# Expert weights in transfers of 2 MB into two neighbouring ring slots, signalled once

## What was changed

Tiles come in pairs: one transfer of 2 MB fills slots `s` and `s + 1` (`s` even), is issued when the later of the two slots is free, and adds 16 once, to the semaphore of the even slot. ScalarE waits for that semaphore for both tiles. The layout in the slots and the order of the tiles are as before. The transfer of the small down bias, which stood between tiles 10 and 11, now stands behind both; that of the gate and up bias, which stood between tiles 0 and 1, stands behind both too.

```diff
--- before.py
+++ after.py
@@ -441,7 +441,8 @@
 
         def landed(eng, e, n):
 
-            s, again = slot_of(e, n), n // SLOTS
+            s = slot_of(e, n) // 2 * 2
+            again = n // SLOTS
             used_by_mixer = USES if s < SLOTS_MIX else 0
             if isinstance(e, int) and e == 0:
                 eng.wait_ge(w_in[s], 16 * (used_by_mixer + again + 1))
@@ -458,7 +459,7 @@
             body(None)
 
         def experts_sync(sp_):
-            def load(e, n):
+            def free(e, n):
 
                 if isinstance(e, int) and e == 0:
                     if n >= SLOTS:
@@ -473,11 +474,18 @@
                     sp_.wait_ge(w_lo, at(0, n + GU - SLOTS) + 1)
                 else:
                     sp_.wait_ge(w_lo, at(e - 1, n + SLOTS) + 1)
-                slot = ring[:, slot_of(e, n), :]
+
+            def load(e, n):
+
+                s_ = slot_of(e, n)
+                free(e, n + 1)
+                slots = ring[:, s_:s_ + 2, :]
                 if n < GU:
-                    sp_.dma_start(slot, gate_up(e, n)).then_inc(w_in[slot_of(e, n)], 16)
+                    sp_.dma_start(slots, a["w_gate_up"][0][e, n * P:(n + 2) * P, :].rearrange("(s p) n -> p s n", p=P)).then_inc(w_in[s_], 16)
                 else:
-                    sp_.dma_start(slot.rearrange("p (k n) -> p k n", k=2), down_tile(e - 1, n - GU)).then_inc(w_in[slot_of(e, n)], 16)
+                    m = n - GU
+                    sp_.dma_start(slots.rearrange("p s (k n) -> p (s k) n", k=2),
+                                  a["w_down"][0][e - 1, m * 2 * P:(m + 2) * 2 * P, :].rearrange("(k p) n -> p k n", p=P)).then_inc(w_in[s_], 16)
 
             def load_gu_bias(e, done):
                 for n in range(4):
@@ -489,21 +497,22 @@
 
             def body(e):
                 if e is None:
-                    for m in range(DN):
-                        sp_.wait_ge(w_lo, at(E - 1, m + SLOTS) + 1)
-                        sp_.dma_start(ring[:, m, :].rearrange("p (k n) -> p k n", k=2), down_tile(E - 1, m)).then_inc(w_in[m], 16)
+                    for m in range(0, DN, 2):
+                        sp_.wait_ge(w_lo, at(E - 1, m + 1 + SLOTS) + 1)
+                        sp_.dma_start(ring[:, m:m + 2, :].rearrange("p s (k n) -> p (s k) n", k=2),
+                                      a["w_down"][0][E - 1, m * 2 * P:(m + 2) * 2 * P, :].rearrange("(k p) n -> p k n", p=P)).then_inc(w_in[m], 16)
                     sp_.wait_ge(e_used, (E - 1) * PER + GU - DN + 1)
                     load_dn_bias(E - 1, bdn_in)
                     return
                 if isinstance(e, int) and e == 0:
-                    for n in (*range(GU - SLOTS, SLOTS), *range(GU - SLOTS)):
+                    for n in (*range(GU - SLOTS, SLOTS, 2), *range(0, GU - SLOTS, 2)):
                         load(0, n)
                     sp_.wait_ge(parts_out, 32)
                     load_gu_bias(0, bgu_in)
-                    for n in range(SLOTS, GU):
+                    for n in range(SLOTS, GU, 2):
                         load(0, n)
                     return
-                for n in range(PER):
+                for n in range(0, PER, 2):
                     load(e, n)
                     if n == 0:
                         sp_.wait_ge(e_used, 1 if isinstance(e, int) and e == 1 else e * PER - (DN - 1) - PER)
```

## The program it belongs to

```python
# x: (1, 512, 1024); w_gate_up: (1, 32, 1024, 2048); w_down: (1, 32, 1024, 1024)
x = x + merged @ w_o[l]                      # the mixers' part
hf = rms_norm(x, ffn_norm_g[l])
logits = (h @ w_router + b_router)
top_val, top_idx = lax.top_k(logits, 4)
gate = jax.nn.softmax(top_val, axis=-1)
def expert_block(args):                      # xb: rows of one expert e
    xb, e = args
    gu = xb @ w_gate_up[e] + b_gate_up[e]
    g, lin = jnp.split(gu, 2, axis=-1)
    g = jnp.minimum(g, 7.0)
    lin = jnp.clip(lin, -7.0, 7.0)
    act = g * jax.nn.sigmoid(1.702 * g) * (lin + 1.0)
    return act @ w_down[e] + b_down[e]
x = x + (sum of the 4 experts' rows, weighted by gate)
```

## Where the time went without the edit

| what | before |
|---|---|
| median of three runs | 1758.2 us |
| the profiled execution: its own time / its span | 1753.43 us / 1751.2 us |
| busy, of the span: PE / DVE / ACT | 96% / 75% / 61% |
| granted TensorE clock, mean | 0.98 |
| 1000 to 1300 us: PE / DVE / ACT busy | 300.00 / 273.16 / 222.96 us |
| 1000 to 1300 us: share of the DMA engines, rate | 1.01, 381 GB/s |
| GB/s in the slices from 700 us to 1700 us | 364 to 390 |
| one expert on the chain of waits (gate and up bias L702 at 666.26 us and again at 701.32 us) | 35.06 us |
| landing of gate and up tiles between 500 and 700 us, median | 5.0 us |

### One profiled run, no edit

One profiled execution on the slowest core, in us unless ns is written; L12 is line 12 of the kernel. 1 busy time (PEld: TensorE's weight loads), 2 busy tenths in 40 slices (PEclk: granted clock), 3 DMA queues, 4 the chain that ended last, 5 costly groups with the idle time before them and its releaser, 6 DMA issues.

```text
span 1751.2 us, 22623 instructions
## 1 busy us (share of the span) xinstructions
PE 1685.0 (96%) x7846; PEld 1359.2 (78%) x7846; DVE 1320.8 (75%) x1022; ACT 1075.1 (61%) x965; POOL 204.2 (12%) x190
## 2 busy tenths in 40 slices
PE   6999999999999699999999999999999999999995
PEld 5768777668887678888888888888888888888884
DVE  5773544344444679899989998999899989998993
ACT  6553235462234366777777777777777777777772
POOL 3300000000000101211121112111211121112110
PEclk9999999999999699999999999999999999999998
DMA  7323121103233689999999999999999999999993
GB/s 262 110 72 106 63 72 49 48 25 120 97 130 136 230 305 345 370 369 389 380 373 370 380 388 374 364 389 386 376 364 382 390 378 368 384 386 373 368 387 110
DMA packets 104872, 480.35 MB, mean 274 GB/s; under 512 B 10320, under 2 KB 10912, under 8 KB 72032
## 3 DMA queue, kind: packets, MB, share of 16 engines
q1 hardware_dynamic: 94864, 450.46, 67.5%
q0 software_dynamic: 8704, 24.75, 6.2%
q10 hardware_dynamic: 1264, 4.59, 0.7%
HBM read 466.58 MB, written 19.86 MB: 278 GB/s over the span
## 4 chain that ended last, share of the span: by engine, by line
PE 93%; DVE 2%; ACT 2%; issue 1%; DMA 0%; POOL 0%; POOLq 0%; ACTq 0%; DVEq 0%
PE ps L719 40%; PE ps L1231 22%; PE ps L740 20%; PE ps L1298 1%; PE ps L689 1%; PE ps L1311 1%; PE ps L696 1%; PE ps L1322 1%; PE ps L707 1%; PE ps L648 1%; PE ps L702 1%; PE ps L1242 1%; PE ps L1282 0%; DMA xg<-hf_scratch,now 0%; PE ps L1263 0%
## 5 line engine op out<-in xcount | busy, mean ns | idle before, releaser
L802 DVE TENSOR_TENSOR el<-ring,eh 128x2048 fp32r<-128x2048 f32 x384 | 860.2, 2284 | 101.9 <-ACT eh L547 101.9
L547 ACT ACTIVATE eh<-ring 128x2048 fp32r<-128x2048 f32 x384 | 728.7, 1917 | 160.8 <-PE ps L719 110.8
L719 PE MATMUL ps<-eh,xh 128*128 128x512 f32 x1024 | 280.0, 396 | 3.3 <-DVE xl L862 3.3
L719 PE MATMUL ps<-eh,xl 128*128 128x512 f32 x1024 | 275.5, 391 | 0.0
L719 PE MATMUL ps<-el,xh 128*128 128x512 f32 x1024 | 275.4, 391 | 0.0
L719 PEld LDWEIGHTS ps<-eh,xh 128*128 128x128 f32 x1024 | 191.3, 189 | 49.1 <-DVE el L802 5.9
L719 PEld LDWEIGHTS ps<-el,xh 128*128 128x128 f32 x1024 | 193.4, 189 | 40.5
L719 PEld LDWEIGHTS ps<-eh,xl 128*128 128x128 f32 x1024 | 193.4, 189 | 40.3
L1378 DVE TENSOR_TENSOR wl<-ring,wh 128x2048 fp32r<-128x2048 f32 x40 | 92.9, 2324 | 90.6 <-ACT wh L1080 90.6
L740 PE MATMUL ps<-eh,ah 128*128 128x512 f32 x512 | 161.2, 396 | 0.0
L740 PE MATMUL ps<-eh,al 128*128 128x512 f32 x512 | 158.2, 390 | 0.0
(11 more groups left out here) (261 smaller groups left out, 1816.5 us busy)
## 6 DMA issues: line engine op xcount, KB each, us to landing
ring<-in_w_gate_up_dram SPq DMA_DIRECT2D x256, 1024.0 KB, 9.2
ring<-in_w_down_dram SPq DMA_DIRECT2D x128, 1024.0 KB, 8.7
ring<-in_w_in_dram SPq DMA_DIRECT2D x26, 1024.0 KB, 5.1
ring<-in_w_mem_kv_dram SPq DMA_DIRECT2D x4, 1024.0 KB, 7.2
ring<-in_w_o_dram SPq DMA_DIRECT2D x4, 1024.0 KB, 5.0
xm<-in_x_dram SPq DMA_DIRECT2D x4, 512.0 KB, 10.8
ring<-in_w_br_sb_dram SPq DMA_DIRECT2D x2, 1024.0 KB, 5.1
ring<-in_w_br_conv_dram SPq DMA_DIRECT2D x2, 1024.0 KB, 5.3
```

The costliest lines, as they stand in the source:

```text
L547: act.activation(eh[:, n % BUFS, :], ring[:, slot_of(e, n), :], ACT.Copy).then_inc(w_hi, 1)
L719: mm = pe.matmul(ps[:, n, :], x_[:, k, :], w_[:, k % BUFS, 512 * n:512 * n + 512], start=False, stop=(k == GU - 1 and z_ == 2))
L802: dve.tensor_tensor(el[:, n % BUFS, :], ring[:, slot_of(e, n), :], eh[:, n % BUFS, :].bitcast(F32), ALU.subtract).then_inc(w_lo, 1)
```

## Expected

The prediction took TensorE to bound the expert stage, at 35.1 us per expert. Eleven already-late experts losing about 1.05 us each add 12 us to 1758.2, giving 1770 us, 8 in 10 between 1753 and 1810.

## Timing with the edit

New time over old: 1.0435, so slower.

| | before | changed |
|---|---|---|
| median | 1758.1 us | 1834.1 us (1827.4 to 1839.2) |
| ratio to before, 95% interval | | 1.0435 [1.0404, 1.0465] |
| the profiled execution's span | 1751.2 us | 1837.0 us |
| 1000 to 1300 us: PE / DVE / ACT busy | 300.00 / 273.16 / 222.96 us | 282.32 / 254.59 / 202.06 us |
| 1000 to 1300 us: share of the DMA engines, rate | 1.01, 381 GB/s | 0.94, 349 GB/s |

The kernel became 76 us slower (a fourth run before the change joined the three, and made the median 1758.1 us). The loss is in the 32 experts: between the first and the last transpose of gathered rows, which frame them, the trace has 1112.4 us before and 1192.5 us after, 80.1 of the 85.8 us by which the spans differ, or 2.5 us for each expert. The profiled execution was the slowest of the four.

A forecast was written before the change was run, and what follows sets the result against it.

The forecast's parts named there:

- TensorE is the bound before the change, and the saved issues are worth nothing: Expert stage: TensorE, 35.1 us per expert, is unchanged; halving weight transfers saves only SyncE 0.37 us each, off the path.
- Tile 10 lands too late, since it goes out with tile 11 and counts as landed with it: Down tiles: issued at 1204.88, landing 8.7 us later at 1213.6, so ScalarE starts tile 10 1.7 us late in every expert.
- The ordinary expert swallows a delay of 1.7 us in 1.8 us of slack: Split of tile 11 before TensorE: 1.8 us slack absorbs the delay; only 11 already-late experts lose about 1.05 us each.
- Gaps between pairs may add to it: Weight-transfer queue: fewer bytes wait there, so gaps between pairs may add to the 12 us loss; no size given.
- The strongest rival, that 2 MB land in some 7 us because the queue is shorter: Down tiles: 2 MB land in some 7 us, not 8.7; tile 10 in time, 1758 us; within 0.2%: 0.33.

## Afterwards

### Why the prediction was wrong

(Tiles 0 to 7 of an expert are its gate and up weights, tiles 8 to 11 the down weights of the expert before; two neighbours make a pair.)

The prediction named the right direction and the right place, and missed the size by a factor of six: 1770 us (1753 to 1810) against 1834 us, +12 us against +76 us. The main cause of the outcome is the coupling of two neighbouring tiles, at the issue and at the landing, in a ring of only six slots. With both couplings put in, the biases where the changed kernel has them and every transfer left at 1 MB, the kernel took 1821.6 us, a ratio of 1.0379 [1.0358, 1.0401] against the changed kernel's 1.0435 [1.0404, 1.0465]: 66 of the 76 us. For the rest TensorE's granted clock is the likeliest cause: it fell to 1.2 GHz five times in the experts of the changed kernel, each time for 1.7 us of work at full clock, 8.5 us by estimate, and not once in those of the kernel with 1 MB. No run tests this by itself.

- **TensorE is the bound before the change, and the saved issues are worth nothing.** Right. It was busy for 300.00 of 300 us in the middle of the experts, and the changed kernel, with half the weight transfers, was not faster than the one that had both couplings in transfers of 1 MB.
- **Tile 10 lands too late, since it goes out with tile 11 and counts as landed with it.** The place was right, and down tiles 8 to 11 are where most of the waits went: ScalarE waited 142.8 us for them, where it had waited 11.5 us, and 68.5 us for gate and up tiles. The size was wrong. I took the 8.7 us of a single tile for the landing of a pair; the pairs took 11.1 us, the median of all down transfers.
- **The ordinary expert swallows a delay of 1.7 us in 1.8 us of slack.** This is the step that failed. The sum charged 1.05 us each to the 11 experts in which a tile had come late before, and nothing to the others. Measured, TensorE waited for the split of a down tile 31 times, 44.5 us in all, and 24 times for the down bias, 17.8 us more, where before it had waited for neither. The step took the delay of one tile in one expert, with everything before it on time. But the split of tile 11 and those of tiles 0 and 1 are what lets the next pairs be issued, so a late landing makes the next issues late, which makes the next landing late. Round this loop the delay is not swallowed, it sets the pace. In the changed kernel the way from the end of the split of tile 11 over the pairs (4, 5), (6, 7), (8, 9) and (10, 11) to where the last is taken is 27.8 us, and 10.2 us more with the activation to the next end of that split: 38.0 us, where TensorE needs 35.1 us. TensorE's share of the chain that ended last fell from 93% to 38%. (The prediction's arithmetic was a little off as well: its rows give 2.0 us of slack and not 1.8, and an expert that was 1.05 us late and comes 1.7 us later loses 0.75 to 0.95 us, some 8 to 10 us in all and not 12. Neither matters beside the 76.)
- **Gaps between pairs may add to it.** Named, and put at nothing in the sum. From 1000 to 1300 us the DMA engines were busy to 1.01 at 381 GB/s before and to 0.94 at 349 GB/s after, with a stretch of 2 us at 12 GB/s in the expert shown and one at 4 GB/s in the next. A queue that is shown busy all the time at the pace that TensorE needs has little in reserve to make up for a gap.
- **The strongest rival, that 2 MB land in some 7 us because the queue is shorter.** It came true only where the queue was dry: the pair (4, 5) landed in 7.4 us there. Behind other transfers they took 8.4 to 11.1 us in the expert shown.

The two halves of the change are not equal and do not add up. With the late issue alone the kernel lost 10.6 us, with the joint landing alone 29.2 us, and with both 66 to 76 us. With one alone the queue never ran dry in the 80 us looked at (lowest share in 2 us 0.65 and 0.68); with both it did (0.03 in transfers of 1 MB, 0.01 in those of 2 MB). That the slack of ScalarE and VectorE against TensorE swallows a part of one delay, and is used up by two, so that every further us is paid for, fits these numbers and is not shown by itself. Putting only the four down tiles of an expert back to single transfers and landings, which are the last part of the queue's way round the loop, brought it to 1786.7 us.

In the dry queue 2 MB took 7.4 us from the issue to the landing, and back to back behind another pair 5.1 us (the pair (8, 9) was taken at 1215.84 and (10, 11) at 1220.95), a difference of 2.3 us. The Trainium skill, on its page DMA: Bandwidth & Descriptors, section Anatomy of one DMA — SWDGE (gpsimd) path, splits the time of a transfer that GpSimd issues into a fixed part of about 2.0 us and a part that grows with the bytes. These transfers are issued by SyncE, and their numbers lie near it. The rule of the Trainium skill on the same page, DMA: Bandwidth & Descriptors, in the section Bandwidth, to batch transfers to 1 MiB or more, was met by the kernel before, and the changed kernel's rate where its queue was full (408 to 422 GB/s between 1212 and 1228 us) was no higher than that of the kernel before in a like stretch (399 to 436 GB/s between 1209 and 1225 us).

Two other suspects were taken away and fell. The bias of the down part, for which TensorE waited 17.8 us in the changed kernel, was not worth these 17.8 us: with that small transfer ahead of the last pair the kernel took 1841.9 us, and between 700 and 1700 us the wait for the next split tile grew from 41.6 to 56.3 us. With both couplings in transfers of 1 MB, too, the kernel was slower with the biases between the tiles (1829.9 us) than with them behind the pair (1821.6 us). More room in the ring helped only where it fed the queue at its dry stretch: two more slots for tiles 10 and 11 left it at 1836.5 us, since the pair, issued some 5 us earlier, landed 15.6 us after its issue in place of 11; two more for tiles 6 and 7 brought it to 1813.8 us.

What stays open: how the 2.5 us per expert divide between the loop through the pair (4, 5) and that through (6, 7), which the traces do not separate; whether a ring with room for both would bring all of it back, which was not tried; what the size of the transfer costs by itself, a few us at most once the stretches at the lower clock are taken off; and why the clock fell in one kernel and not in another with nearly the same waits.

### What to carry to other kernels

Price a coarser transfer by what it does to the ring, not by the issues that it saves: a pair that is freed and signalled together takes up to one tile's time from the lead at each end, and in this ring of three pairs beside a busy queue that was more than the reserve. When a late landing delays the work that frees the slots, do not subtract it from the slack once; follow it round until it comes back to itself, and compare the length of that loop with the time of the bound engine. And when the wait that the profile names is taken away, expect the next one on the same loop to take its place. When two kernels are compared for one cause, change one thing between them, and look at the granted clock of both.

### What the runs showed of the hardware

A transfer's place in the queue counted for more than the moment of its issue: with the pair (10, 11) issued 5 us earlier it landed 15.6 us after the issue in place of 11, and, counted from the split of tile 11, its first tile was taken only 0.5 us sooner.

Short waits of TensorE can cost more than their length: after 1.97 us of waiting its granted clock fell from 2.4 to 1.2 GHz, and the matmuls that followed lost another 1.7 us. It did not always fall: after 1.44 us of the same wait at 1231.18 us the clock stayed at its full value. The kernel before, whose TensorE was never idle from 700 to 1700 us, had no such fall in that time.

The adding scatter and the row gather beside the weights seem to cost more than their bytes: while they ran (issued at 1199.75 and 1203.09; the gather takes some 9.4 us to land), the DMA engines were fully busy (1.01 to 1.05 between 1204 and 1212 us) at 289 to 348 GB/s for all queues together, against 408 to 422 GB/s some us later, and the pair (8, 9) came 7.4 us after the pair before it (1246.42 to 1253.84 in the next expert) where (10, 11) took 5.1 us. The Trainium skill, on the page DMA: Bandwidth & Descriptors, section Issuing engines are not separate DMA queues, says that transfers from different issuing engines run on the same 16 DMA engines and interleave there, and this stretch of the trace fits it. No run leaves the gather or the scatter out, so their price is read from the coincidence in time alone.
